# Latent half of an output product in three passes of rounded parts, with POOL and VectorE making the parts

**Profile.** How to read it: one execution, slowest core, us unless ns; L and a number is a source line. 1 busy time by engine, 2 the same in 40 slices (tenths; PEclk the granted TensorE clock), 3 DMA queues, 4 the chain that set the end, 5 groups by cost and what they waited for, 6 DMA issues and landing times.

```text
span 1425.9 us, 19295 instructions
## 1 busy us (share of the span) xinstructions
PE 1098.5 (77%) x8457; PEld 622.2 (44%) x8457; DVE 466.8 (33%) x952; ACT 321.2 (23%) x618; POOL 87.0 (6%) x114
## 2 busy tenths in 40 slices
PE   9999766698485656999995656655565689999998
PEld 7657312253131112798641211211121179754997
DVE  5636203101110100687630100100010067665774
ACT  4502110000310000375220000000000046543640
POOL 1311100000000000041120000000000000000100
PEclk9999878899688878999998877888788899999999
DMA  9959999999999999938999999999999984123720
GB/s 365 415 184 361 421 427 427 428 426 426 427 428 427 427 428 423 403 134 347 415 394 426 427 429 427 427 427 428 427 427 428 424 353 160 60 74 152 301 99 30
DMA packets 42923, 501.27 MB, mean 352 GB/s; under 512 B 6622, under 2 KB 8116, under 8 KB 13656
## 3 DMA queue, kind: packets, MB, share of 16 engines
q1 hardware_dynamic: 38432, 492.96, 82.8%
q10 hardware_dynamic: 2408, 5.78, 1.2%
q0 software_dynamic: 2000, 1.29, 0.3%
HBM read 498.92 MB, written 1.10 MB: 351 GB/s over the span
## 4 chain that ended last, share of the span: by engine, by line
DMA 47%; PE 38%; DVE 7%; ACT 5%; issue 1%; SPq 1%; POOL 0%; DVEq 0%; ACTq 0%; POOLq 0%
DMA weight_ring<-in_moe_w_gate_up 37%; DMA weight_ring<-in_u_down 8%; PE bank L1423 6%; PE bank L369 5%; PE bank L370 3%; PE bank L371 3%; PE bank L372 3%; PE bank L1453 2%; PE bank L647 2%; DMA weight_ring<-in_u_last 2%; DVE weight_ring_rounded L410 1%; PE bank L415 1%; SPq L559 1%; PE bank L1072 1%; PE bank L1868 1%
## 5 line engine op out<-in xcount | busy, mean ns | idle before, releaser
L1423 PE MATMUL bank<-weight_ring,expert_tokens 128*32 128x512 f32 x1952 | 290.5, 729 | 174.1 <-DMA weight_ring<-in_moe_w_gate_up 169.2
L1423 PEld LDWEIGHTS bank<-weight_ring,expert_tokens 128*32 128x32 f32 x1952 | 62.3, 122 | 375.6 <-DMA weight_ring<-in_moe_w_gate_up 214.4
L1453 PE MATMUL bank<-weight_ring,actT 128*32 128x256 f32 x1760 | 143.0, 484 | 62.3 <-DMA weight_ring<-in_u_down 53.9
L1657 DVE TENSOR_TENSOR act<-silu,bank 128x256 f32<-128x256 f32 x32 | 13.5, 421 | 402.4 <-ACT silu L1774 402.4
L1453 PEld LDWEIGHTS bank<-weight_ring,actT 128*32 128x32 f32 x1760 | 66.2, 134 | 130.6 <-DMA weight_ring<-in_u_down 58.4
L1774 ACT ACTIVATE silu<-bank 128x256 f32<-128x256 f32 x32 | 12.3, 385 | 451.0 <-PE bank L1423 451.0
L1671 DVE COPY expert_outs<-bank 32x256 f32<-32x256 f32 x60 | 25.1, 418 | 233.5 <-PE bank L1453 232.6
L410 DVE TENSOR_TENSOR weight_ring_rounded<-weight_ring,weight_ring_rounded 128x1024 fp32r<-128x1024 f32 (+1 forms) x76 | 89.3, 1234 | 13.8 <-ACT weight_ring_rounded L394 13.6
L394 ACT CAST weight_ring_rounded<-weight_ring 128x1024 fp32r<-128x1024 f32 (+1 forms) x72 | 69.9, 1045 | 19.4 <-DMA weight_ring<-in_u_qkv 9.5
L1791 ACT COPY expert_outs<-bank 32x256 f32<-32x256 f32 x60 | 21.9, 365 | 212.1 <-PE bank L1453 211.4
L528 POOL TENSOR_TENSOR norm_rstd<-norm_var,minus_half 128x1 f32<-128x1 f32 x12 | 12.1, 1010 | 842.6 <-DVE norm_var L1706 646.9
(11 more groups left out here) (520 smaller groups left out, 1836.2 us busy)
## 6 DMA issues: line engine op xcount, KB each, us to landing
weight_ring<-in_moe_w_gate_up SPq DMA_DIRECT2D x122, 2048.0 KB, 36.5
weight_ring<-in_u_down SPq DMA_DIRECT2D x55, 2048.0 KB, 37.1
weight_ring<-in_u_ada SPq DMA_DIRECT2D x9, 2048.0 KB, 8.9
weight_spare<-in_moe_w_gate_up SPq DMA_DIRECT2D x6, 2048.0 KB, 40.8
weight_spare<-in_u_down SPq DMA_DIRECT2D x5, 2048.0 KB, 41.3
weight_ring<-in_u_last SPq DMA_DIRECT2D x16, 512.0 KB, 34.4
weight_ring<-in_u_lru SPq DMA_DIRECT2D x4, 2048.0 KB, 21.2
weight_spare<-in_u_ada SPq DMA_DIRECT2D x3, 2048.0 KB, 13.4
```

What stands on the lines that cost most here:

```text
L1423: last = pe.matmul(up[CAP * j:CAP * (j + 1), :], B.xs[:, t, e * CAP:(e + 1) * CAP], w[:, t % 2, :, j, :], start=(t == 0), stop=(t == T - 1))
L1453: last = pe.matmul(K[3][CAP * q:CAP * (q + 1), 0:QC], B.actT[i][:, s, j * CAP:(j + 1) * CAP], w[:, jj, s, q, :], start=(j == 0 and s == 0) ...
```

**Old kernel.**

- median of 3 runs: 1428.52 us (1427.71 to 1428.88)
- profiled execution, span: 1425.9 us
- PE busy: 1098.5 us (77%)
- DVE busy: 466.8 us (33%)
- ACT busy: 321.2 us (23%)
- POOL busy: 87.0 us (6%)
- chain that ended last: DMA 47%, PE 38%, DVE 7%, ACT 5%
- full-precision output product of the even stage (L369, even_yT): 64 PE records, 29.3 us
- 1250 to 1270 us: PE, DVE, ACT, POOL busy: 19.78, 15.50, 9.39, 1.64 us
- 1270 to 1290 us: 17.47, 11.71, 8.29, 0.00 us
- 1290 to 1310 us: 20.00, 10.65, 7.46, 0.00 us

**Computes.**

```python
def even_mixer(...):
    ...
    y_gla = rms_norm(o_gl, gla_norm_g).reshape(B, n, GLA_V_W).astype(h_lat.dtype) * jax.nn.silu(gg_l)
    ...
    o_ml = mla_latent_blocks(qn_l, qr_l,
                             jnp.concatenate([kn_c, kn_l], 1),
                             jnp.concatenate([krot_c, krot_l], 1),
                             jnp.concatenate([vm_c, vm_l], 1))
    y_mla = o_ml * jax.nn.silu(mg_l)
    y_lat = jnp.einsum('bne,ed->bnd', jnp.concatenate([y_gla, y_mla], -1), w_out)
    ...
# second_block, for each layer:
        x = layer_norm_2(DEEPNORM_ALPHA * x + gate[:, None, :] * y_lat, post_ln_g[l], post_ln_b[l])
```

**Patch.** The four latent tiles of the output product no longer take the 32-bit operands. Each operand is given as a rounded part and the rest, and three matmuls (rest x rounded, rounded x rest, rounded x rounded) are summed in the bank. VectorE makes the parts of the gated outputs: it writes `y_mla` whole, once more rounded, and then the difference. POOL makes the parts of the weights, in eight operations of 1024 columns (a multiplication by one that rounds, and a subtraction, four times), once `gla_turned` has come. The GLA tiles are computed as before. Six semaphores are merged into two.

```diff
@@ even_tensor
-        w = self.out_weights(names)
-        for half in range(H):
-            for c in range(2):
-                for j in range(GH, T):
-                    pe.wait_ge(*sig.after(*y_event(j)))
-                    last = self.out_step(banks[2 * half + c], y, w[c], j, half)
-                last.then_inc(*sig.tell("out_product", ("out_product", "even", half, c), ("free", names[c])))
+        for half, c in ((0, 0), (0, 1), (1, 0), (1, 1)):
+            rows = slice(half * P, (half + 1) * P)
+            for j in range(T - GH):
+                pe.wait_ge(*sig.after("mla_split", j))
+                pe.wait_ge(*sig.after("out_split", c, j // 2))
+                last = self.product(banks[2 * half + c], (B.y_mla_hi[:, j, rows], B.y_mla_lo[:, j, rows]),
+                                    (B.out_hi[c][:, j, :], B.out_lo[c][:, j, :]), start=False, stop=(j == T - GH - 1))
+            last.then_inc(*sig.tell("out_product", ("out_product", "even", half, c), ("free", names[c])))
@@ even_pool
         self.even_order("pool", None, None, self.linear_pool(), self.latent_pool())
+        self.out_weights_pool()
         self.norm_pool("even", 0)
@@
+    def out_weights_pool(self):
+        sig, g, B = self.sig, self.g, self.B
+        flat = lambda w, q: w[:, 2 * q:2 * q + 2, :].rearrange("p t c -> p (t c)")
+        g.wait_ge(*sig.after("gla_turned", 1))
+        g.memset(B.one, 1.0).then_inc(*sig.tell("one", ("one",)))
+        g.wait_ge(*sig.after("one"))
+        for c in range(2):
+            g.wait_ge(*sig.after("arrived", f"even_out{c}"))
+        for c, q in ((0, 0), (1, 0), (0, 1), (1, 1)):
+            g.tensor_tensor(flat(B.out_hi[c], q), flat(B.out_raw[c], q),
+                            B.one.to_broadcast([P, UNIT // 4]), ALU.mult).then_inc(
+                *sig.tell("out_rounded", ("out_rounded", c, q)))
+            g.wait_ge(*sig.after("out_rounded", c, q))
+            g.tensor_tensor(flat(B.out_lo[c], q), flat(B.out_raw[c], q), flat(B.out_hi[c], q), ALU.subtract).then_inc(
+                *sig.tell("out_split", ("out_split", c, q)))
@@ latent_vector
                 v.tensor_tensor(B.yT[:, GH + j, :], K[7][:, j % 2 * S:(j % 2 + 1) * S], B.mgT[:, j, :], ALU.mult).then_inc(
+                    *sig.tell("mla_y", ("mla_y_whole", j)))
+                v.tensor_tensor(B.y_mla_hi[:, j, :], K[7][:, j % 2 * S:(j % 2 + 1) * S], B.mgT[:, j, :], ALU.mult).then_inc(
                     *sig.tell("mla_y", ("mla_y", j), ("free", "latents")))
+                v.wait_ge(*sig.after("mla_y", j))
+                v.tensor_tensor(B.y_mla_lo[:, j, :], B.yT[:, GH + j, :], B.y_mla_hi[:, j, :], ALU.subtract).then_inc(
+                    *sig.tell("mla_split", ("mla_split", j)))
@@ buffers
-    B.yT, B.mgT = M.take("even_yT", T, S), M.take("mgT", GH, S)
+    (B.yT, low), B.mgT = M.take_both("even_yT", T, S), M.take("mgT", GH, S)
+    B.y_mla_lo = low[:, GH:T]
@@
+    B.y_mla_hi = M.place("mla_y_hi", h_at + 1024, [T - GH, S], F32R)
@@
+    B.out_hi, B.out_raw, B.out_lo, B.one = [], [], [], M.place("one", M.size - UNIT - 8, [1])
+    for c in range(2):
+        slot = B.place_of[f"even_out{c}"]
+        B.out_hi.append(M.place(f"even_out_hi{c}", M.size - UNIT + c * UNIT // 2, [T - GH, 512], F32R))
+        for dst, ring_view in ((B.out_raw, B.slot), (B.out_lo, B.slot_r)):
+            dst.append(ring_view[slot][:, UNIT // 2:UNIT].rearrange("p (t c) -> p t c", t=T - GH))
```

More of the change, by code:

```diff
@@ L1147, in side_vector @@
         v.tensor_scalar(B.ctx_var, B.ctx_mv[:, :, 1], 1.0, EPS_SECOND, ALU.mult, ALU.add).then_inc(
-            *sig.tell("ctx_variance", ("ctx_variance",)))
+            *sig.tell("variance", ("ctx_variance",)))
         v.wait_ge(*sig.after("ctx_deviation"))
@@ L1272, in side_pool @@
         g.wait_ge(*sig.after("ctx_variance"))
-        g.tensor_tensor(B.ctx_rstd, B.ctx_var, B.minus_half[:, 0:H], ALU.pow).then_inc(*sig.tell("ctx_deviation", ("ctx_deviation",)))
+        g.tensor_tensor(B.ctx_rstd, B.ctx_var, B.minus_half[:, 0:H], ALU.pow).then_inc(*sig.tell("deviation", ("ctx_deviation",)))
         for _ in range(4 + 5):
@@ L2124, in second_moments_vector @@
         v.tensor_scalar(B.flat_var[:, half:half + 1], mv[:, 1:2], EPS_SECOND, None, ALU.add).then_inc(
-            *sig.tell("flat_variance", ("flat_variance", stage, half)))
+            *sig.tell("variance", ("flat_variance", stage, half)))
         if half == 0:
@@ L2170, in flat_pool @@
         g.tensor_tensor(B.flat_rstd[:, one], B.flat_var[:, one], B.minus_half[:, 0:1], ALU.pow).then_inc(
-            *sig.tell("flat_deviation", ("flat_deviation", stage, half)))
+            *sig.tell("deviation", ("flat_deviation", stage, half)))
     def gated_residual_vector(self, stage, banks, gate, tmp, halves=range(H)):
@@ L2276, in even_tensor @@
         self.even_order("tensor", run, None, self.linear_tensor(), self.latent_tensor())
-        _, banks, y, y_event, names, _ = self.even_out()
-        w = self.out_weights(names)
-        for half in range(H):
-            for c in range(2):
-                for j in range(GH, T):
-                    pe.wait_ge(*sig.after(*y_event(j)))
-                    last = self.out_step(banks[2 * half + c], y, w[c], j, half)
-                last.then_inc(*sig.tell("out_product", ("out_product", "even", half, c), ("free", names[c])))
+        _, banks, _, _, names, _ = self.even_out()
+        for half, c in ((0, 0), (0, 1), (1, 0), (1, 1)):
[6 more added lines that the diff above has]
+            last.then_inc(*sig.tell("out_product", ("out_product", "even", half, c), ("free", names[c])))
     def even_narrow_tensor(self, w, h):
@@ L3032, in odd_vector @@
         v.wait_ge(*sig.now("v_moments"))
-        v.tensor_scalar(B.v_var, B.v_mv[:, :, 1], 1.0, EPS_SECOND, ALU.mult, ALU.add).then_inc(*sig.tell("v_variance", ("v_variance",)))
+        v.tensor_scalar(B.v_var, B.v_mv[:, :, 1], 1.0, EPS_SECOND, ALU.mult, ALU.add).then_inc(*sig.tell("variance", ("v_variance",)))
         self.split_weights_vector("odd_fg")
@@ L3176, in odd_pool @@
         g.wait_ge(*sig.after("v_variance"))
-        g.tensor_tensor(B.v_rs, B.v_var, B.minus_half[:, 0:H * NG], ALU.pow).then_inc(*sig.tell("v_deviation", ("v_deviation",)))
+        g.tensor_tensor(B.v_rs, B.v_var, B.minus_half[:, 0:H * NG], ALU.pow).then_inc(*sig.tell("deviation", ("v_deviation",)))
         for half in range(H):
```

**Estimate beforehand.** Bound by a chain alternating between TensorE and VectorE: latent attention, latent tiles of the output product, gated residual and norms. Terms -1.3 + 0.85 + 0.55 + 0.2 = +0.3 us gave 1428.8 us, range 1426.7 to 1431.2.

**Outcome.** The kernel now needs 0.54% more time.

| | median | ratio to the kernel before |
|---|---|---|
| before | 1428.70 us | |
| changed | 1436.07 us | 1.0054, 95% interval [1.0042, 1.0067] |

The change costs 7.4 us, 6.0 to 9.6 us by the interval. The profiled executions span 1425.9 us and 1433.7 us.

The account below looks back on a forecast made before the run.

Parts of the forecast that it names:

- the term for VectorE's operations beside POOL: Latent attention loop, while POOL splits the weights: VectorE operations beside POOL get slower, 0.2 us added in all.
- The rival that was named: POOL and VectorE slow each other, POOL operations over 4 us, last weights after 1308, end about 1433 us; slower had 0.14.
- The added VectorE operations: Two more per latent tile, 0.85 us together: first tile loses 0.85 us, third 0.55, second has about 1 us of slack.
- The 0.3 us of slack that the forecast gave the third tile: Third latent tile: scaling ends at 1297.70, TensorE could begin the transposes only near 1298.0, so 0.55 us lost.
- The gain of the three-pass products: Last latent products of half 0: 5.4 us instead of 7.08, VectorE takes the second bank sooner, gain 1.3 us.
- The second half of the tokens: Half 1 gains 1.7 us more on TensorE, but VectorE is busy with half 0's norm, so none reaches the end.
- the prediction's words that no transfer ends a wait: Where the change acts, the weights have long arrived and no transfer ends a wait.

**Why the prediction was wrong.**

The prediction forecast no change that matters, 1428.8 us with a range up to 1431.2. The kernel took 1436.07 us, 7.4 us more than before; in a second timing it took 6.2 us more.

**The main cause** is POOL's pass over the weights: eight instructions of 128x1024, 1.9 to 2.6 us each, run beside the latent attention's loop, in which TensorE waits for VectorE's scores. A VectorE operation that reads its large operands from SBUF waits until the POOL instruction that is running has ended. In the changed kernel's trace four operations were held so, 1.60 to 1.93 us long instead of 0.42 to 0.49, and each ended 0.28 to 0.29 us after POOL's. With POOL's eight instructions left out, so that the products read other weights' parts and the output is not the right one, the changed kernel took 1428.27 us beside 1434.25 us with them, on one chip: 6.0 us of difference. With each of the eight cut in four it took 1429.79 us, 1.9 us over the kernel before instead of 6.2 to 7.4, for the same work. With the eight instructions alone added to the kernel before, it took 1431.88 us, 3.95 us more than before.

**The step that failed** is the term for VectorE's operations beside POOL. The prediction put it at 0.2 us. Its measured size in the changed kernel's trace is 4.2 us: 1.37 in the round of the first held scaling and 2.86 in the rounds of the other three operations, by the starts of the same operations in the two traces. The second trace of the changed kernel gives 3.7 us by the same reading, if its second fall of the clock is set apart. The 0.2 us rested on no row, and stood for each operation getting a little slower. In these traces the operations that read SBUF instead waited for the end of a whole POOL instruction. A round of the loop holds one such scaling of the scores, and where a tile is gated also the subtraction; with POOL busy from 1276.3 to 1294.1 us nearly without a gap, four of the five that began in this time were held. The Trainium skill says so in "SBUF — State Buffer", section "Who interferes with whom": a VectorE operation in a two-port mode, or one with two SBUF inputs against a GpSimd operation that reads SBUF, shares a port pair with GpSimd, and whoever has it first keeps it for the whole instruction. This case's trace agrees: the scaling, with one SBUF tile, was held to 1.93 us, and the subtraction of two to 1.90 us. The same section of the Trainium skill says that a VectorE operation with at most one SBUF input, outside those modes, does not contend, and the trace agrees there too: the reduction of a 128x512 bank took 0.68 us beside POOL, as it does alone. That the scaling runs in a two-port mode is not shown by a trace.

**The rival that was named** had the wrong path. The prediction did say that POOL and VectorE could slow each other, but expected harm from it only if POOL needed over 4 us for each operation, so that the weights came late. POOL needed 1.9 to 2.6 us, near the 2.1 us forecast, and had ended at 1294.1, 18 us before the products asked for its result. POOL was on time; what it held up on the way was the loss.

**A fall of TensorE's clock** was in no term. Between 1272 and 1278 us the changed kernel's granted clock went to 0.50, which is the level of 1.2 GHz (stretches of 2 us: PE, PEld, DVE, ACT and POOL busy, clock, DMA share, GB/s):

```profile
1272.00:1274.00 2.00, 0.70 (x4) 0.73 (x5) 1.93 (x6) 0.13 (x2) 0.00 (x0) 0.80 0.00 0
1274.00:1276.00 2.00, 2.00 (x11) 2.00 (x10) 1.09 (x3) 1.23 (x3) 0.00 (x0) 0.50 0.00 0
1276.00:1278.00 2.00, 2.00 (x9) 1.00 (x8) 0.68 (x1) 0.00 (x0) 1.76 (x2) 0.84 0.00 0
```

It costs 1.2 us here by the offset to the trace before, and with the 4.2 us makes up the 5.4 us by which the latent loop is longer than without POOL's pass. TensorE had been idle for 2.10 us before it. The kernels without POOL's pass had the same 2.1 us of idling at that place and kept the full clock. The first line is of the changed kernel, the second of the one without POOL's pass:

```profile
1273.30 1.09 PE L2773 MATMUL bank<-ident,mla_scores 128*128 128x128 f32 x4 [2.10 <-DVE mla_scores L2845]
```

```profile
1272.52 0.63 PE L2773 MATMUL bank<-ident,mla_scores 128*128 128x128 f32 x4 [2.10 <-DVE mla_scores L2845]
```

The three traces without POOL's pass kept the clock, and each of the four with it lost it somewhere in the loop. Yet in both traces of the changed kernel this first fall came before POOL's first operation (at 1276.16 in the first trace), so POOL cannot have started it. Two other falls did come behind held VectorE operations: one with POOL's pass alone, after 2.83 us of idling, which cost 1.6 us, and a second one in the second trace of the changed kernel, after 2.67 us of idling, which cost about 1.7 us; the first trace idled for the same 2.67 us there and kept its clock. So why and when the clock falls stays open.

**The added VectorE operations** were rightly placed. The prediction had 0.85 us for the first tile and 0.55 for the third, nothing for the second. With these operations alone added to the kernel before, the latent loop grew by 0.79 us at the first tile, nothing at the second and 0.79 at the third, 1.58 us in all (1.40 forecast), and the kernel took 1430.05 us, 2.1 us over before. The 0.3 us of slack that the forecast gave the third tile was misread: in the trace before, the scaling ends at 1297.70 and the transposes begin at 1297.84, right behind it.

**The gain of the three-pass products** was nearly right: 1.3 us forecast for the first half of the tokens, 1.0 to 1.3 us measured between the last latent gating and the odd stage in the five traces that have these products, 0 in the two experiments without them. The second half of the tokens indeed brought nothing: VectorE was still at the norm of the first half. In the changed kernel's trace that norm was done 1.3 us sooner after the last gating than before, as forecast, but 0.3 us of it did not reach the odd stage. There, against the prediction's words that no transfer ends a wait, TensorE waited for the gate weights of the odd stage, whose transfer starts when the last latent gating is done and took 13.7 us (chain of waits of the changed kernel):

```profile
1313.75 13.73 DMA weight_ring<-in_u_ada
...
1327.53 1.93 PE bank L957 x64
```

**The sum** of the terms as measured in the changed kernel's trace: 1.6 (parts) + 4.2 (held operations) + 1.2 (clock) - 1.0 (products) = 6.0 us. In its second trace it is 1.6 + 3.7 + 2.9 (two falls of the clock) - 1.3 = 6.9 us. The timed 7.4 us has an interval of 6.0 to 9.6 us and the second timing gave 6.2 us, so about 1.4 us of the 7.4 is not accounted for and may be the spread between executions.

**What to carry to other kernels.**

Before work goes to POOL beside a chain that alternates with VectorE, list the VectorE operations of one round that read only SBUF: each can wait for the rest of one POOL instruction, whatever POOL's own deadline is. If POOL has slack, cut its work into short instructions (here 256 columns instead of 1024 took 4.4 to 5.5 us off the loss), or place it where VectorE reads from PSUM or is idle. A gain behind such a loop (1.0 to 1.3 us here) is soon smaller than the cost of preparing it inside the loop.

**What the runs showed of the hardware that was not expected.**

- A held VectorE operation ends 0.27 to 0.29 us after the POOL operation, nearly alike for 128x512 scalings (0.49 us alone) and 128x256 subtractions (0.42 us alone). That is less than its own time alone, so it pays the rest of POOL's instruction, less 0.1 to 0.2 us: with POOL's pass alone, a scaling that began 0.24 us before POOL's end took 0.52 us. Which part of its own work lies ahead of the wait is not shown.
- It also goes the other way: in the changed kernel, where a scaling started at 1282.61, just before a POOL subtraction, the subtraction took 2.55 us instead of 2.34.
- After the same 2.1 us of idling TensorE kept its full clock in three traces and lost it in two of the changed kernel and one of its form in quarter pieces. After the same 2.67 us further on it kept it in one trace of the changed kernel and lost it in the other. The price of a fall was 0.9 to 1.7 us in this loop.
